# Output-stage transposes one part earlier, weight splits of two stages and the norm's epsilon moved to GpSimd, two memsets moved to VectorE

### Which function is being tuned?

```python
# first block, for each of two layers
x = layer_norm(ALPHA * x + 0.5 * swiglu(x, ffn1_w_in[l], ffn1_w_out[l]), ln_g[l, 0], ln_b[l, 0])
x = layer_norm(ALPHA * x + hybrid_mixer(x, ...), ln_g[l, 1], ln_b[l, 1])   # x @ w_in, attention, @ w_out
x = layer_norm(ALPHA * x + 0.5 * swiglu(x, ffn2_w_in[l], ffn2_w_out[l]), ln_g[l, 2], ln_b[l, 2])
...
# second block
for i in range(DEPTH):
    if i % 2 == 0:   # S5 state space and pooling
        mix = jnp.concatenate([out_a, out_b], axis=-1) @ ab_w_out[j]
    else:
        mix = stick_breaking_attention(x @ sb_w_qkv[j]) @ sb_w_out[j]
    x = layer_norm_2(DEEPNORM_ALPHA * x + mix, ln_mix_g[i], ln_mix_b[i])
    ple = (p[i] @ ple_w_proj[i]) * jax.nn.sigmoid(x @ ple_w_gate[i])
    ffn = grouped_moe(x, router_w, router_bias, moe_w1[i], moe_w3[i], moe_w2[i])
    x = layer_norm_2(DEEPNORM_ALPHA * x + ffn + ple, ln_ffn_g[i], ln_ffn_b[i])
```

### What was edited?

Five things. (1) In the output products of the hybrid and S5 stages (`second_tile`) and of stick-breaking, `turn_x(0)` comes after the second part of the second tile's last four (after part(1,1)) in place of the third (part(1,2)). (2) GpSimd splits units 4 to 12 of each hybrid stage (before: 7 to 12) and units 4 to 15 of stick-breaking (before: none); VectorE splits those no more. (3) Epsilon is added to the variance by GpSimd, just ahead of its power, and no more by VectorE. (4) The memsets of `fresh`, a constant of stick-breaking, go from GpSimd to the start of VectorE's program of that stage. (5) VectorE splits the third unit of stick-breaking behind the norm that precedes the stage, ahead of its first low_xt(1) and of those memsets.

```diff
--- before.py
+++ after.py
@@ -226,7 +226,6 @@
         sub_rstd = sem("sub_rstd")
         mix_ready = sem("mix_ready")
         left_ready = sem("left_ready")
-        fresh_ready = sem("fresh_ready")
         taken_ready = sem("taken_ready")
         w_ready = sem("w_ready")
         s5_loaded = sem("s5_loaded")
@@ -496,26 +495,27 @@
                     pool.tensor_tensor(lo[n % RAW][:, :], raw[n % RAW][:, :], hi[n % RAW][:, :].bitcast(F32), ALU.subtract)\
                         .then_inc(lo_ready, 1)
 
-            def ln_rstd():
+            def ln_rstd(eps):
                 pool.wait_ge(const_made, 7)
                 for t in range(TT):
                     pool.wait_ge(var_ready, seen(var_ready))
-                    pool.tensor_tensor(rstd[:, t], moments[:, t, 1:2], minus_half[:, 0:1], ALU.pow).then_inc(rstd_ready, 1)
+                    link(pool.tensor_scalar(rstd[:, t], moments[:, t, 1:2], eps, None, ALU.add))
+                    pool.tensor_tensor(rstd[:, t], rstd[:, t], minus_half[:, 0:1], ALU.pow).then_inc(rstd_ready, 1)
 
             def next_ln(g, b):
                 pool.wait_ge(x_ready, seen(x_ready, 2 * TT))
                 load_ln(g, b)
 
             for l in range(DEPTH):
-                ln_rstd()
+                ln_rstd(4 * LN_EPS)
                 next_ln(a["ln_g"][l, 1], a["ln_b"][l, 1])
                 start = (l * 2 + 1) * FF_UNITS + l * HYBRID_UNITS
-                split_low(start + 7, start + HYBRID_UNITS)
+                split_low(start + 4, start + HYBRID_UNITS)
                 pool.wait_ge(squares, seen(squares, TT))
                 link(pool.tensor_scalar(srs, ssq, 1.0 / P, RMS_EPS, ALU.mult, ALU.add))
                 pool.tensor_tensor(srs, srs, minus_half[:, 0:1].broadcast_to([P, TT, DIFF_HEADS]), ALU.pow)\
                     .then_inc(sub_rstd, 1)
-                ln_rstd()
+                ln_rstd(LN_EPS)
                 next_ln(a["ln_g"][l, 2], a["ln_b"][l, 2])
                 if l == DEPTH - 1:
 
@@ -551,17 +551,15 @@
                     pool.tensor_tensor(n5[b][:, j], s5[:, b], trig[i // 4 % 2][:, j, q:q + 1, :].broadcast_to([P, 2, T]),
                                        ALU.mult).then_inc(st_ready, 1)
 
-            ln_rstd()
+            ln_rstd(LN_EPS)
             next_ln(a["ln_ffn_g_2"][0], a["ln_ffn_b_2"][0])
-            ln_rstd()
+            ln_rstd(LN_EPS)
             next_ln(a["ln_mix_g_2"][1], a["ln_mix_b_2"][1])
             load_p(1)
-            link(pool.memset(fresh, 0.0))
-            for at in (P, ROW - 1):
-                pool.memset(fresh[:, :, at:at + 1], 1.0).then_inc(fresh_ready, 1)
-            ln_rstd()
+            split_low(BEFORE_MOE[0] + 4, BEFORE_MOE[0] + STICK_UNITS)
+            ln_rstd(LN_EPS)
             next_ln(a["ln_ffn_g_2"][1], a["ln_ffn_b_2"][1])
-            ln_rstd()
+            ln_rstd(LN_EPS)
             pool.wait_ge(gb_loaded, 2 * 16 * 10)
 
         def mm3(pe, dst, left, right, start, stop):
@@ -672,7 +670,7 @@
 
                 for at in range(4):
                     part(1, at)
-                    if at == 2:
+                    if at == 1:
                         turn_x(0)
 
             def turn_h(p=False):
@@ -923,8 +921,8 @@
                 part(0, 2)
                 part(0, 3)
                 part(1, 1)
+                turn_x(0)
                 part(1, 2)
-                turn_x(0)
                 part(1, 3)
 
             def s5_and_pool():
@@ -1693,22 +1691,22 @@
                 product(0)
                 low_half(0, turn_bank[0])
                 split_to(FF_UNITS + 2)
-                norm_tile(0, k, 2 * ALPHA, 4 * LN_EPS, x_ready, [lambda: dve.wait_ge(y_half, seen(y_half))] * 2)
+                norm_tile(0, k, 2 * ALPHA, x_ready, [lambda: dve.wait_ge(y_half, seen(y_half))] * 2)
                 product(1)
                 low_half(1, h_bank[0])
                 low_xt(0)
-                norm_tile(1, k, 2 * ALPHA, 4 * LN_EPS, x_ready, [lambda: dve.wait_ge(y_half, seen(y_half)),
-                                                                  lambda: wait_units(FF_UNITS)])
+                norm_tile(1, k, 2 * ALPHA, x_ready, [lambda: dve.wait_ge(y_half, seen(y_half)),
+                                                     lambda: wait_units(FF_UNITS)])
                 base[0] += FF_UNITS
 
             def matrix_norm(k, units, cols=(0, 1)):
 
-                norm_tile(0, k, ALPHA, LN_EPS, x_ready, [lambda: dve.wait_ge(y_half, seen(y_half))] * 2, cols)
+                norm_tile(0, k, ALPHA, x_ready, [lambda: dve.wait_ge(y_half, seen(y_half))] * 2, cols)
                 low_xt(0)
-                norm_tile(1, k, ALPHA, LN_EPS, x_ready, [lambda: wait_units(units - 1), lambda: wait_units(units)], cols)
+                norm_tile(1, k, ALPHA, x_ready, [lambda: wait_units(units - 1), lambda: wait_units(units)], cols)
                 base[0] += units
 
-            def norm_tile(t, k, coef, eps, done, waits, cols=(0, 1)):
+            def norm_tile(t, k, coef, done, waits, cols=(0, 1)):
 
                 for n_, c in enumerate(cols):
                     waits[n_]()
@@ -1718,8 +1716,7 @@
                     dve.wait_ge(dve_link, seen(dve_link, 1 + n_))
                     dve.bn_stats(stats[:, t, c, :], x[:, t, c * 512:(c + 1) * 512]).then_inc(dve_link, 1)
                 dve.wait_ge(dve_link, seen(dve_link))
-                link(dve.bn_aggr(moments[:, t, :], stats[:, t].rearrange("p c s -> p (c s)")))
-                dve.tensor_scalar(moments[:, t, 1:2], moments[:, t, 1:2], eps, None, ALU.add).then_inc(var_ready, 1)
+                dve.bn_aggr(moments[:, t, :], stats[:, t].rearrange("p c s -> p (c s)")).then_inc(var_ready, 1)
                 dve.wait_ge(var_ready, seen(var_ready))
                 dve.wait_ge(gb_loaded, 32 * (k + 1))
                 link(dve.scalar_tensor_tensor(out=x[:, t, :], in0=x[:, t, :], scalar=moments[:, t, 0:1],
@@ -1798,7 +1795,8 @@
             def hybrid(l):
                 low_xt(1)
                 for j in range(4):
-                    split_to((4, 6, 7, 7)[j])
+                    if j == 0:
+                        split_to(4)
                     wait_units((2, 4, 6, 7)[j])
                     for t in range(TT):
                         bank_ = y_bank[t][j % 2]
@@ -1903,19 +1901,21 @@
                     low_block(t, 0, t)
                 for t in range(TT):
                     low_block(t, 1, t)
-                leave_split(HYBRID_UNITS - 7)
+                leave_split(HYBRID_UNITS - 4)
                 split_to(HYBRID_UNITS + 2)
                 matrix_norm(3 * l + 1, HYBRID_UNITS, (1, 0))
 
             def stick_breaking():
+                link(dve.memset(fresh, 0.0))
+                for at in (P, ROW - 1):
+                    ins = dve.memset(fresh[:, :, at:at + 1], 1.0)
+                    link(ins)
                 low_xt(1)
 
                 def weights(p):
                     b = p % 2
                     dve.wait_ge(left_ready, p + 1)
-                    if p == 0:
-                        dve.wait_ge(fresh_ready, 2)
-                    else:
+                    if p >= 1:
                         dve.wait_ge(w_ready, p)
                     flat = [v.rearrange("p c k -> p (c k)")[:, ::-1] for v in (after, left[:, b], fresh)]
                     link(dve.tensor_tensor_scan(*flat, 1.0, ALU.mult, ALU.add))
@@ -1930,9 +1930,10 @@
                                       xt_hi[:, 2 * b:2 * b + 2, :].bitcast(F32), ALU.subtract).then_inc(xt_lo_ready, 1)
 
                 for j in range(6):
+                    if j == 0:
+                        split_to(4)
                     if j == 5:
                         weights(0)
-                    split_to(2 * j + 4 if j < 5 else STICK_UNITS)
                     wait_units(2 * j + 2)
                     for t in range(TT):
                         if j < 4:
@@ -1948,6 +1949,7 @@
                         low_bank(p // 2 - 2)
                 for b in (2, 3):
                     low_bank(b)
+                leave_split(STICK_UNITS - 4)
                 split_to(STICK_UNITS + 2)
                 matrix_norm(8, STICK_UNITS)
 
@@ -2171,11 +2173,13 @@
                         split()
                 dve.wait_ge(x_mixed, seen(x_mixed, TT))
                 done = x_ready if l < DEPTH - 1 else x_final
-                norm_tile(0, 7 + 2 * l, 1.0, LN_EPS, done, [lambda: dve.wait_ge(y_half, seen(y_half))] * 2)
+                norm_tile(0, 7 + 2 * l, 1.0, done, [lambda: dve.wait_ge(y_half, seen(y_half))] * 2)
                 if l < DEPTH - 1:
                     split()
                     low_xt(0)
-                norm_tile(1, 7 + 2 * l, 1.0, LN_EPS, done, [lambda: dve.wait_ge(moe_out, l + 1)] * 2)
+                norm_tile(1, 7 + 2 * l, 1.0, done, [lambda: dve.wait_ge(moe_out, l + 1)] * 2)
+                if l < DEPTH - 1:
+                    split_to(3)
 
             def mix_input():
```

### What does the profiler show before the change?

One profiled execution on the slowest core, in us unless ns is written; L12 is line 12 of the kernel. 1 busy time (PEld: TensorE's weight loads), 2 busy tenths in 40 slices (PEclk: granted clock), 3 DMA queues, 4 the chain that ended last, 5 costly groups with the idle time before them and its releaser, 6 DMA issues.

```text
span 1887.5 us, 24150 instructions
## 1 busy us (share of the span) xinstructions
PE 1787.5 (95%) x9722; PEld 1327.3 (70%) x9722; DVE 953.6 (51%) x1313; ACT 611.0 (32%) x750; POOL 149.4 (8%) x123
## 2 busy tenths in 40 slices
PE   6999999999999999999999678999998999999996
PEld 5888878788878888777887336855554777755553
DVE  3654767555555556768546994511113666511113
ACT  3543443443344335436434212210002344110110
POOL 1000051000000004110000340000000000000000
PEclk9999999999999999999999788999999999999998
DMA  7555532555455545064555002799998433799993
GB/s 274 186 179 198 195 118 90 200 188 191 178 201 184 194 178 201 24 239 179 190 188 185 21 0 89 286 422 421 421 422 322 162 134 123 313 421 421 422 422 127
DMA packets 59710, 420.43 MB, mean 223 GB/s; under 512 B 6737, under 2 KB 6737, under 8 KB 10225
## 3 DMA queue, kind: packets, MB, share of 16 engines
q1 hardware_dynamic: 55728, 404.78, 55.4%
q0 software_dynamic: 3904, 14.55, 2.3%
HBM read 418.25 MB, written 1.05 MB: 222 GB/s over the span
## 4 chain that ended last, share of the span: by engine, by line
PE 84%; DVE 9%; ACT 3%; issue 2%; POOL 1%; DMA 1%; DVEq 0%; POOLq 0%; ACTq 0%
PE hh L1089 12%; PE y L569 10%; PE y L571 10%; PE y L570 10%; PE hh L569 8%; PE hh L571 8%; PE hh L570 8%; PE turn L1115 6%; PE y L1128 3%; PE turn L1013 3%; ACT w_hi L1243 1%; DVE w_lo L1631 1%; DVE work L2054 1%; PE turn L685 1%; DVE work L2063 1%
## 5 line engine op out<-in xcount | busy, mean ns | idle before, releaser
L1631 DVE TENSOR_TENSOR w_lo<-raw,w_hi 128x2048 fp32r<-128x2048 f32 x181 | 410.9, 2289 | 159.2 <-ACT w_hi L1243 159.1
L1243 ACT ACTIVATE w_hi<-raw 128x2048 fp32r<-128x2048 f32 x193 | 364.6, 1912 | 64.9 <-DMA raw<-units 64.9
L569 PE MATMUL hh<-w_hi,xt_hi 128*128 128x512 f32 x704 | 279.8, 397 | 1.8 <-DVE xt_lo L1736 1.8
L571 PE MATMUL hh<-w_hi,xt_lo 128*128 128x512 f32 x704 | 275.3, 391 | 0.0
L570 PE MATMUL hh<-w_lo,xt_hi 128*128 128x512 f32 x704 | 275.2, 391 | 0.0
L569 PE MATMUL y<-w_hi,xt_hi 128*128 128x512 f32 (+1 forms) x480 | 191.7, 399 | 7.0 <-DVE xt_lo L2080 2.8
L571 PE MATMUL y<-w_hi,xt_lo 128*128 128x512 f32 (+1 forms) x480 | 186.9, 389 | 0.0
L570 PE MATMUL y<-w_lo,xt_hi 128*128 128x512 f32 (+1 forms) x480 | 186.9, 389 | 0.0
L569 PEld LDWEIGHTS hh<-w_hi,xt_hi 128*128 128x128 f32 x704 | 132.9, 189 | 30.1 <-DVE xt_lo L1736 2.9
L571 PEld LDWEIGHTS hh<-w_hi,xt_lo 128*128 128x128 f32 x704 | 132.7, 188 | 28.4
L570 PEld LDWEIGHTS hh<-w_lo,xt_hi 128*128 128x128 f32 x704 | 132.9, 189 | 26.3
(11 more groups left out here) (298 smaller groups left out, 2144.1 us busy)
## 6 DMA issues: line engine op xcount, KB each, us to landing
raw<-units SPq DMA_DIRECT2D x289, 1024.0 KB, 10.6
late<-units SPq DMA_DIRECT2D x96, 1024.0 KB, 11.3
ln_gb<-ln_g POOLq DMA_DIRECT2D x6, 512.0 KB, 4.0
ln_gb<-ln_b POOLq DMA_DIRECT2D x6, 512.0 KB, 5.6
x_rows<-x POOLq DMA_DIRECT2D x2, 512.0 KB, 10.0
work<-window_matrices POOLq DMA_DIRECT2D x1, 1024.0 KB, 11.0
ln_gb<-ln_mix_g POOLq DMA_DIRECT2D x2, 512.0 KB, 4.4
ln_gb<-ln_mix_b POOLq DMA_DIRECT2D x2, 512.0 KB, 5.3
```

The source lines that it names most:

```text
L569: pe.matmul(dst, left[0], right[0], start=start, stop=False)
L571: return pe.matmul(dst, left[1], right[0], start=False, stop=stop)
L1243: act.activation(hi[r][:, :], raw[r][:, :], ACT.Copy).then_inc(hi_ready, 1)
L1631: dve.tensor_tensor(lo[r][:, :], raw[r][:, :], hi[r][:, :].bitcast(F32), ALU.subtract)\
```

### How fast was the old version?

| | |
|---|---|
| time, median of three | 1888.57 us (1888.32 to 1889.26) |
| the profiled execution | 1889.26 us, span 1887.5 us |
| TensorE matmul busy | 1787.5 us, 95% |
| VectorE busy | 953.6 us, 51% |
| ScalarE busy | 611.0 us, 32% |
| GpSimd busy | 149.4 us, 8% |
| chain that ended last | PE 84%, DVE 9%, ACT 3%, issue 2%, POOL 1%, DMA 1% |
| mean granted clock of TensorE | 0.978 of full speed |

### What did the forecast say?

TensorE, busy for 95% of the span, was taken to bound the kernel. The terms 2 x 2.1 + 2.1 + 0.5 = 6.8 us, less up to 1 us absorbed, led to 1894.8 us, between 1890.8 and 1898.5.

### Faster or slower?

New time over old: 1.0136, so slower.

The changed kernel took 1914.34 us (median of four, 1912.47 to 1915.82) against 1888.91 us: 1.0136 times the time of before, 95% interval 1.0122 to 1.0150, so 25.7 us slower by the ratio (25.4 us by the medians; losses in us given for a run below are worked out from its ratio). The direction was forecast, the size was not: 1894.8 us was expected and 1898.5 us was the upper bound.

The account below looks back on a forecast made before the run.

Parts of the forecast that it names:

- TensorE stalls 2.1 us in each of three outputs, in the S5 output not: Output products of both hybrid layers and stick-breaking: earlier transposes wait about 2.1 us each for normalized rows; S5 0.
- Nothing later gives it back: After the moved transposes: the stalls are not recovered, as the next products wait only 0.3 us for xt_lo.
- Three stalls of 2.1 us: Sum's largest term, for the moved transposes in two hybrid outputs and stick-breaking's: 2 x 2.1 + 2.1 us.
- GpSimd's splits take 4.6 us against 5.3 us per unit, so it keeps up, and TensorE gains nothing: Splits moved to GpSimd: 4.6 us each against 5.3 us in which TensorE uses up a unit; no gain.
- Epsilon on GpSimd: 0.1 us longer for first tiles, 0.2 us shorter for second, near zero in sum: Norms: one short GpSimd instruction replaces 0.15 us on VectorE; first tiles 0.1 us longer, second 0.2 us shorter.
- 0.5 us at the start of stick-breaking: Before xt_lo: third split (2.3 us) fills VectorE's 2.56 us idle time, memsets of fresh overrun it by 0.5 us.
- Up to 1 us absorbed by the experts' weight stream: Experts stages: their weight stream was to absorb up to 1 us of the summed loss.
- The rival, a gain from VectorE's freed time: VectorE, freed of 18 splits, starts norms earlier and attention chains tighten: about 1884 us; faster by over 0.2% given 0.07.

### Why was the prediction right in its sign and wrong in its size?

**Main cause.** The change made the kernel 25.7 us (1.36%) slower through two parts of nearly equal weight. With only the transposes put one part earlier, the kernel took 1899.22 us against 1889.73 us (+0.54%): TensorE stalls until the rows of tile 0 are written. With only stick-breaking's units 4 to 15 split by GpSimd, it took 1899.62 us (+0.57%): GpSimd's splits hold VectorE's instructions of the attention, for which TensorE waits. The changed kernel with these two undone was back at 1890.89 us against 1889.08 us (+0.11%).

**"TensorE stalls 2.1 us in each of three outputs, in the S5 output not": right.** The stalls measured 2.0 us each in the changed kernel and 1.8 to 1.9 us with the transposes alone; in the S5 output there was none, and the delay against the kernel before stayed at 9.0 us from tile 0 to tile 1. The reading behind it holds: take the time at which the last part before the new place ends, and the time at which the rows are written, and compare. In the kernel before, the transposes of the first hybrid output started 0.1 us after the rows were written (320.43 against 320.34); there was no slack to take, and moving them moved only the wait.

**"Nothing later gives it back": right. "Three stalls of 2.1 us": a term that was too small.** The sum took 6.3 us for three stalls; the part cost about 10.2 us when moved alone. There the 1.8 us stall in stick-breaking's output was followed by a stretch of 4 us at a granted clock of 0.57, where the kernel before ran at 1.00 (bounds, sum, busy us and instructions of PE, PEld, DVE, ACT and POOL, then the granted clock, DMA share, GB/s):

```profile
1596.00:1608.00 12.00, 12.00 (x83) 10.87 (x82) 9.93 (x12) 3.12 (x6) 1.65 (x3) 1.00 0.77 289
```

That output lost 3.9 us. The stage behind it lost 1.6 us more, with the clock at 0.82 and 0.75 in two stretches; but with only the splits moved, and no stall in that output, the clock was as low at the same work (0.74 and 0.84 from 1606 to 1614), so these 1.6 us can't be put down to the stall. In the first hybrid output the clock stayed at 1.00 behind the stall, alone (2.3 us lost) and in the changed kernel (2.5 us). In the second it stayed at 1.00 with the transposes alone (2.3 us lost) and fell to 0.64 in the changed kernel (4.1 us lost). The Trainium skill, "TensorE: Matmul & The Clock Gate", section "What's actually happening", says that the chip watches TensorE's activity in windows that run freely of the kernel, so that one kernel has more or fewer slow matmuls at its start from run to run. The traces agree for a stall within a kernel: at the same place, a stall of 1.9 us had 1.00 behind it in one trace and one of 2.0 us had 0.64 in another.

**"GpSimd's splits take 4.6 us against 5.3 us per unit, so it keeps up, and TensorE gains nothing": the step that failed worst.** This term was put at nothing, and with only stick-breaking's splits moved the kernel lost 10.8 us. GpSimd did keep up, and no product waited for a w_lo of GpSimd's. But the step asked only whether the splits come in time, not what they do to VectorE meanwhile. During stick-breaking's attention VectorE runs a scan (1.77 us) and a product (0.96 us) per pair of heads, all of whose operands lie in SBUF, and TensorE's transposes need each result. Beside GpSimd's splits they took 4.98 and 5.07 us: each got through only once a GpSimd split had ended, one VectorE instruction per split (the scan ended 1.63 us after the third of four splits, the product 0.81 us after the fourth). TensorE waited 6.2 us, its clock fell to 0.50 and stayed at 0.50 to 0.56 for two more stretches of 4 us, and the stage lost 10.0 us. When GpSimd split only units 4 to 11, which end before the scans, the time was that of before (ratio 1.0000). So it is the overlap, not GpSimd's slower split, that costs.

The mutual exclusion is what the Trainium skill states in "SBUF — State Buffer", section "SBUF: two separate sides": VectorE and GpSimd share a port pair, which one instruction holds to its end, and a VectorE instruction with two SBUF inputs needs it against a GpSimd one that reads SBUF. The trace agrees: scan and product stretch; with the splits alone moved, VectorE's copies out of PSUM at 1541.19 took their usual 1.29 us for two, within a split that ran from 1538.32 to 1542.89.

The kernel before already showed this, in its hybrid stage. Its first attention product took 2.29 us and ended 0.28 us after one of GpSimd's splits, where later ones of the same line took 0.48 to 0.64 us:

```profile
258.02 4.59 POOL L496 TENSOR_TENSOR w_lo<-raw,w_hi 128x2048 fp32r<-128x2048 f32 x1
...
260.60 2.29 DVE L1840 SCALAR_TENSOR_TENSOR work<-work,small 128x256 f32<-128x256 f32 x1
```

A group whose instructions of one shape differ fourfold in length is a sign to look for what ran beside the long ones.

**"Epsilon on GpSimd: 0.1 us longer for first tiles, 0.2 us shorter for second, near zero in sum": right for the first tiles, wrong for the second.** GpSimd's addition took 1.23 to 1.31 us in all twenty norms, because it is released by the same instruction as VectorE's 128x1024 subtraction (1.28 us), which starts first and holds it. VectorE then waits 0.85 us for rstd in every tile. Before, that wait was 0.54 us for tile 0, whose power was held in the same way (1.59 us), and none for tile 1, since GpSimd's power of tile 1 (0.55 us) ran beside the subtraction. So a first tile's norm got 0.13 us longer and a second tile's 0.6 us longer. With epsilon alone moved, the kernel took 1892.02 us against 1889.73 us (+0.12%, interval 0.02 to 0.22%), 2.3 us.

**"0.5 us at the start of stick-breaking": too small by the traces, not resolved by the times.** The third split and the memsets did overrun VectorE's idle time, as forecast, but TensorE's first product then waited 2.64 us for xt_lo in the changed kernel and 1.68 us with the two large parts undone, against 0.28 us before: 2.4 and 1.4 us more. The time of the latter kernel (+0.11%, interval 0.02 to 0.21%) doesn't tell this from the cost of epsilon.

**"Up to 1 us absorbed by the experts' weight stream": wrong.** The first experts stage gave nothing back: the changed kernel was 9.1 us behind the kernel before at its start and 9.2 us at its end. **The rival, a gain from VectorE's freed time**, did not come: TensorE had no wait for VectorE's splits in those stages that could be removed, and eight splits fewer on VectorE in stick-breaking, or six in the hybrid stages, changed nothing (ratios 1.0000 and 1.0002).

What stays open: how much of the 10 us of either part is clock in the mean of many runs. Steps of 1 to 1.6 us come and go between traces in stages that a change doesn't touch (with epsilon alone the delay against before is 1.0 us at the end of the second hybrid stage, 2.9 us at the S5 output and 1.8 us at stick-breaking's output). One of them goes with the clock: over the 16 us around the start of stick-breaking, where TensorE waits for the new rows in every kernel, the mean granted clock was 0.68 before and 0.79 with the transposes alone and with epsilon alone, and both traces regain 1.2 to 1.3 us there. Why the clock differs was not followed, and a single trace fixes each term only to about that much.

### What carries over to other kernels?

Before moving work to an idle GpSimd, list the VectorE instructions on the path that run at that time and read two operands from SBUF: here GpSimd's instructions of 4.6 us made two of 1 to 2 us take 5 us each, while the same work placed beside PSUM copies, ahead of the critical stretch, cost nothing. An earlier place for an instruction in TensorE's program helps only if its input is there by then; work out the slack from the end of the preceding product and the time the input is written, and price the stall at more than its length where the granted clock falls after it. When work goes to another engine, look also at what it is now released together with: the addition of 128 numbers took 1.24 us because it started 0.1 us behind a wide VectorE instruction, and each second tile's norm got 0.6 us longer.

### What did the runs show that was not expected?

- GpSimd's small instruction is held by VectorE's 128x1024 subtraction when it starts 0.1 us after it (addition 1.24 us at 1462.77 against a subtraction from 1462.64; the power of tile 0 in the kernel before, 1.59 us), but the power of tile 1 in the kernel before, which started only 0.04 us after the subtraction (1469.69 against 1469.65), took 0.55 us. Which comes first seems to be settled in some hundredths of a microsecond. Once, with the two large parts undone, the addition started 0.44 us after the subtraction (1879.16 against 1878.72); it took only 0.93 us and ended 0.09 us after the subtraction's end, so it is that end which sets its length.
- In stick-breaking's attention, while both engines have work queued, they take turns: third split, scan, fourth split, product. The fourth split, which started while the scan was under way, took 5.77 us, where the others took 4.51 to 4.71 us.
- A stall of 1.8 to 2.0 us of TensorE was followed by a granted clock of 0.57 to 0.66 over 4 us in stick-breaking's output in both kernels that had the stall, by 1.00 in the first hybrid output in both, and in the second by 0.64 in one and 1.00 in the other.
